# A decoder layer on eight cores: query blocks c and 15-c per core, with keys in absolute order, in place of 256 consecutive queries

## The diff under test

Core c owns the token blocks c and 15-c of 128, each with two halo tokens before it (260 columns in all instead of 258). Keys stand in absolute order, the same for every core. The lower block of every core lies in tiles 0 to 3, so in tiles 7 to 4 only the upper block is computed, and a unit takes two heads of it; in tiles 3 to 0 a unit is one head with both blocks, as before. That makes 56 units instead of 71. The halo unit now has 32 rows, comes first in every tile, and its weights ride in the columns of the product with v, which lets the product of 32 x 512 go. No mask is added to the scores: the scan starts at zero and adds a one at the query's own position. The copy of the carry moves from DVE to POOL. The prologue loads and splits the own tokens, the 128 tokens before each block, and tile 7 apart; all columns u, p and v are made before the loop, v for four blocks instead of three; the squares are summed by a reduction on DVE, not by additions on POOL. In tiles 7 to 4 the eight half jobs are spread over five steps.

```diff
-OWN = S // NCORES
 HALO = 2
-TOK = OWN + HALO
-TW = OWN
+BW = HALO + P
+NBLK = 2
+OWN = NBLK * P
+TOK = NBLK * BW
+NHALO = NBLK * HALO
+TW = 256
...
-HEADS = list(range(NHB))
-UNITS = [(T, h) for T in range(NT - 1, -1, -1)
-         for h in (HEADS if T == NT - 1 else HEADS + [NHB] if T else [0, NHB] + HEADS[1:])]
+PW = FRONT + P
+FIRSTW = NBLK * PW
+HALO_ROWS = NHB * NHALO
+HALF = NT // 2
+HALO_UNIT = ()
+UNITS = [(T, heads) for T in range(NT - 1, -1, -1)
+         for heads in [HALO_UNIT, *([(2 * p, 2 * p + 1) for p in range(NHB // 2)] if T >= HALF else [(h,) for h in range(NHB)])]]
...
-EXTRAS = [("u", 0), ("p", 0), ("p", 1), ("u", 1), ("v", 1), ("v", 2), ("v", 0)]
-VFIRST = 4
-PIECES = [("u", 0), ("p", 0), ("p", 1), ("u", 1), ("v", 0), ("v", 1)]
+X_OWN, X_PREV = NT + 1, NT
+SQ_TILES = (X_OWN, X_PREV, NT - 1)
+EXTRAS = [("p", 0), ("p", 1), ("u", 0), ("u", 1), ("v", 0), ("v", 1)]
+NUP = 4
+W_Q, W_UP, W_CTX, W_K, W_V, W_END = 0, 8, 16, 20, 28, 36
...
+def half_jobs(n):
+    T, s = step_in_tile(n)
+    if not T:
+        return []
+    some = [[0, 1], [2, 3], [4, 5], [6], [7]][s] if T >= HALF else [s] if s < 8 else []
+    return [(4 * (NT - T) + a // 2, a % 2) for a in some]
...
             for q in range(XQ):
-                load_x(NT - 1, q)
+                load_x(X_OWN, q)
                 load_w(2 * q)
                 load_w(2 * q + 1)
-            for w in range(8, 16):
+            for w in range(W_UP, W_CTX):
                 load_w(w)
-            for w in range(16, 24):
+            load_x(X_PREV, 0)
+            load_x(X_PREV, 1)
+            load_w(W_CTX)
+            load_w(W_CTX + 1)
+            load_x(X_PREV, 2)
+            load_x(X_PREV, 3)
+            load_w(W_CTX + 2)
+            load_w(W_CTX + 3)
+            sp.dma_start(m["inv_count"][:], io["inv_count"]).then_inc(count_loaded, 16)
+            load_x(NT - 1, 0)
+            load_x(NT - 1, 1)
+            load_w(W_K)
+            load_w(W_K + 1)
+            load_x(NT - 1, 2)
+            load_x(NT - 1, 3)
+            for w in range(W_K + 2, W_V):
                 load_w(w)
-            load_x(NT - 2, 0)
-            load_x(NT - 2, 1)
-            sp.dma_start(m["halo_mask_f32"][:], io["halo_mask"]).then_inc(hm_loaded, 16)
-            for c in range(3):
-                load_piece(c)
+            sp.dma_start(m["query_at"][:], io["query_at"]).then_inc(at_loaded, 16)
+            sp.dma_start(m["sgu_g"][:], io["sgu_g"].to_broadcast([P, 256])).then_inc(sgug_loaded, 16)
+            for w in range(W_V, W_V + 4):
...
+            def bring_carry(n):
+                if n == 0:
+                    pool.wait_ge(carry_ready, 1)
+                    pool.wait_ge(w_split, W_END)
+                    pool.wait_ge(q_moved, 64)
+                if carry_from(n):
+                    pool.wait_ge(carried, carry_from(n))
+                if n >= RING:
+                    pool.wait_ge(weighted, n - RING + 1)
+                pool.tensor_copy(carry_col(n), carry_of(n)).then_inc(carry_in, 1)
             def weigh(n):
-                T, h = UNITS[n]
                 r, w = rows(n), parts(n)
                 pool.wait_ge(scan_done, n + 1)
-                pool.tensor_copy(m["carry"][0:r, h, 0:w], m["keep"][0:r, n % RING, 0:w, 0]).then_inc(carried, 1)
+                pool.tensor_copy(carry_of(n), m["keep"][0:r, n % RING, 0:w, 0]).then_inc(carried, 1)
                 pool.wait_ge(gate_done, n + 1)
+                pool.wait_ge(carry_in, n + 1)
                 g = m["gate"][0:r, n % RING, 0:w]
                 pool.tensor_tensor(g, m["keep"][0:r, n % RING, 0:w, 1:TW + 1], g, ALU.mult).then_inc(weighted, 1)
...
+            def sum_squares_x(X):
+                i = SQ_TILES.index(X)
+                dve.wait_ge(xsq_done, XQ * (i + 1))
+                if i:
+                    dve.wait_ge(stat_done, i)
+                dve.tensor_reduce(m["x_sum"][:, 0:x_width(X)], x_squares(X)[:].rearrange("p k t -> p t k"), AX_X, ALU.add).then_inc(x_summed, 1)
...
+            def mark_queries(T):
+                if T == NT - 1:
+                    dve.wait_ge(at_loaded, 16)
+                    dve.wait_ge(index_ready, 1)
+                else:
+                    dve.wait_ge(scan_done, FIRST[T])
+                dve.tensor_scalar(m["here"][:], m["key_index"][:], m["query_at"][:, 0, T:T + 1], None, ALU.is_equal)
+                dve.tensor_scalar(m["halo_here"][:], m["key_index"][0:HALO_ROWS], m["query_at"][0:HALO_ROWS, 1, T:T + 1], None, ALU.is_equal).then_inc(here_ready, 1)
...
             def scan(n):
-                T, h = UNITS[n]
+                T, heads = UNITS[n]
                 r, w = rows(n), parts(n)
+                if n == FIRST[T]:
+                    dve.wait_ge(here_ready, NT - T)
                 dve.wait_ge(keep_done, n + 1)
-                if T == NT - 1 or (h == NHB and T == NT - 2):
-                    dve.wait_ge(carry_ready, 1)
-                else:
-                    dve.wait_ge(carried, UNITS.index((T + 1, h)) + 1)
+                dve.wait_ge(carry_in, n + 1)
                 keep = m["keep"][0:r, n % RING]
-                dve.tensor_copy(keep[:, 0:w, TW], m["carry"][0:r, h, 0:w]).then_inc(carry_in, 1)
-                dve.wait_ge(carry_in, n + 1)
-                for b in range(w):
-                    back = keep[:, b][:, ::-1]
-                    s = dve.tensor_tensor_scan(back, back, back, 1.0, ALU.mult, ALU.bypass)
+                start = m["here"] if heads else m["halo_here"]
+                for x in range(w):
+                    back, before = keep[:, x, 0:TW][:, ::-1], keep[:, x, TW:TW + 1]
+                    if heads and T < HALF and part_block(n, x) == 1:
+                        s = dve.tensor_tensor_scan(back, back, back, before, ALU.mult, ALU.bypass)
+                    else:
+                        s = dve.tensor_tensor_scan(back, back, start[:, ::-1], before, ALU.mult, ALU.add)
                 s.then_inc(scan_done, 1)
...
+                if T == NT - 1:
+                    dve.tensor_copy(y_h, y_acc[:, 0:TOK]).then_inc(y_added, 1)
+                elif T == HALF - 1:
+                    dve.wait_ge(y_folded, h + 1)
+                    dve.tensor_copy(y_h[:, 0:BW], y_acc[:, 0:BW])
+                    dve.tensor_tensor(y_h[:, BW:TOK], y_h[:, BW:TOK], y_acc[:, BW:TOK], ALU.add).then_inc(y_added, 1)
                 else:
-                    dst, src, first = m["y_halo"][:, half], y_acc[0:4 * NHB], T == NT - 2
-                if first:
-                    dve.tensor_copy(dst, src).then_inc(y_added, 1)
+                    dve.wait_ge(y_added, sum_index(T + 1, h) + 1)
+                    dve.tensor_tensor(y_h, y_h, y_acc[:, 0:TOK], ALU.add).then_inc(y_added, 1)
...
             def scores(n):
-                T, h = UNITS[n]
-                pe.wait_ge(k_moved, 64 * (2 * (NT - 1 - T) + (2 if h == NHB else h // 4 + 1)))
+                T, heads = UNITS[n]
+                pe.wait_ge(k_moved, 64 * (2 * (NT - 1 - T) + 2))
                 if n == 0:
                     pe.wait_ge(q_moved, 64)
                 if n >= 2:
                     pe.wait_ge(gate_done, n - 1)
                 zz = z[n % 2]
-                if h < NHB:
-                    for b in range(BPT):
-                        out, own = zz[:, b * TW:(b + 1) * TW], slice(HALO + b * P, HALO + (b + 1) * P)
-                        diag = T == NT - 1
-                        pe.matmul(out, m["q_t"][:, h, 0, own], k_t[T % 2][:, h], start=True, stop=False)
-                        mm = pe.matmul(out, m["q_t"][:, h, 1, own], k_t[T % 2][:, h], start=False, stop=not diag)
-                        if diag:
-                            mm = pe.matmul(out, ident_bf, m["mask"][:, b * TW:(b + 1) * TW], start=False, stop=True)
+                if heads:
+                    for x in range(2):
+                        h, b = part_head(n, x), part_block(n, x)
+                        out, own = zz[:, x * TW:(x + 1) * TW], slice(b * BW + HALO, (b + 1) * BW)
+                        for a in range(2):
+                            mm = pe.matmul(out, m["q_t"][:, h, a, own], k_t[T % 2][:, h], start=a == 0, stop=a == 1)
                 else:
-                    out, diag = zz[0:2 * NHB, 0:TW], T == NT - 2
-                    if diag:
+                    if n == 0:
                         pe.wait_ge(q_halo_ready, 2)
-                    for hh in range(NHB):
+                    for h in range(NHB):
                         for a in range(2):
-                            mm = pe.matmul(out, q_halo(hh, a), k_t[T % 2][:, hh], start=hh == a == 0, stop=hh == NHB - 1 and a == 1 and not diag)
-                    if diag:
-                        mm = pe.matmul(out, ident_bf[:, 0:2 * NHB], m["halo_mask"][:], start=False, stop=True)
+                            mm = pe.matmul(zz[0:HALO_ROWS, 0:TW], q_halo(h, a), k_t[T % 2][:, h], start=h == a == 0, stop=h == NHB - 1 and a == 1)
                 mm.then_inc(scores_done, 1)
...
             def turn(r):
```

(112 more changed lines are left out.)

1035 lines of the change are left out of this document (516 added, 519 removed).

## What the kernel has to compute

```python
def stick_breaking_attention(q, k, v):            # 8 heads of 64, 2048 tokens, blocks of 128 queries
    z = einsum(qb, k) * HEAD_DIM ** -0.5
    mask = s_idx[None, :] < t_idx[:, None]        # keys strictly before the query
    log_1m = where(mask, log_sigmoid(-z), 0.0)
    tail = cumsum(log_1m, axis=3, reverse=True) - log_1m
    att = where(mask, exp(log_sigmoid(z) + tail), 0.0)
    return einsum(att, v)

# the layer, D_MODEL 1024, D_FF 2816
h = rmsnorm(x, norm1_g);  proj = h @ w_in         # a_in (u, v), q, k, v, p_in
y_a = chunked_sgu(a_in, ...)                      # gelu, per-head norm, causal product inside chunks of 128
y_b = stick_breaking_attention(q, k, v)
y_c = causal_pool_mixer(p_in, ...)                # trailing means over 2, 4, 8, 16 tokens
y = per-head rmsnorm(concat(y_a, y_b, y_c));  x = x + y @ w_o
h = rmsnorm(x, norm2_g);  z = h @ w_up
zc = conv_b + sum_k pad(z)[:, k:k + S] * conv_w[k]   # causal, width 3: needs two tokens before
x = x + (silu(g) * u) @ w_down;  out = rmsnorm(x)
```

## Where the time went without the edit

| | us |
|---|---|
| time of the kernel, median of 2 runs | 630.39 (630.27 to 630.5) |
| span of the profiled execution, slowest core (core 5) | 619.7 |
| spans of the eight cores | 610.7 to 619.7 |
| PE busy | 580.9 (94%) |
| DVE busy | 412.9 (67%) |
| ACT busy | 322.2 (52%) |
| POOL busy | 330.0 (53%) |
| mean granted TensorE clock, core 5 | 0.979 |

### Profiler output for the unedited kernel

One profiled execution on the slowest core, in us unless ns is written; L12 is line 12 of the kernel. 1 busy time (PEld: TensorE's weight loads), 2 busy tenths in 40 slices (PEclk: granted clock), 3 DMA queues, 4 the chain that ended last, 5 costly groups with the idle time before them and its releaser, 6 DMA issues.

```text
span 619.7 us, 11502 instructions; the slowest of 8 cores (610.7 to 619.7 us)
## 1 busy us (share of the span) xinstructions
PE 580.9 (94%) x4321; PEld 544.3 (88%) x4321; DVE 412.9 (67%) x741; ACT 322.2 (52%) x565; POOL 330.0 (53%) x319
## 2 busy tenths in 40 slices
PE   6897699999999999999999989998999999999995
PEld 6787698897898988989899777898899999999994
DVE  3655568888677686776867588686666776664442
ACT  5653456554464544645444355464767666544440
POOL 5426796665453554535635237463888889700000
PEclk8999799999999999999999988999999999999998
DMA  6889513416043250332303032384587666226501
GB/s 165 253 253 232 131 35 89 125 51 154 19 103 86 59 144 21 103 86 66 105 1 86 28 119 68 115 293 137 183 255 230 207 198 183 115 61 202 184 24 68
DMA packets 34886, 78.02 MB, mean 126 GB/s; under 512 B 5904, under 2 KB 14608, under 8 KB 34704
## 3 DMA queue, kind: packets, MB, share of 16 engines
q1 hardware_dynamic: 34832, 77.30, 42.6%
HBM read 65.34 MB, written 1.05 MB: 107 GB/s over the span
## 4 chain that ended last, share of the span: by engine, by line
PE 56%; DVE 13%; issue 10%; POOL 10%; ACT 5%; DMA 5%; SPq 0%; POOLq 0%; DVEq 0%; ACTq 0%
PE proj L137 7%; PE proj L138 7%; PE proj L139 7%; PE turned L137 5%; PE turned L138 5%; PE turned L139 5%; DVE keep L1179 4%; DMA w_raw<-in_w_qkv 3%; PE turned L1624 3%; PE z L137 2%; PE z L138 2%; PE z L139 2%; POOL gate L682 2%; PE y_acc L1642 2%; POOL w_raw L688 2%
## 5 line engine op out<-in xcount | busy, mean ns | idle before, releaser
L1179 DVE TENSOR_TENSOR_SCAN keep<-keep 128x257 f32<-128x257 f32 (+1 forms) x135 | 104.3, 812 | 2.4
L682 POOL TENSOR_TENSOR gate<-keep,gate 128x512 f32<-128x512 f32 (+1 forms) x71 | 81.4, 1146 | 0.0
L807 POOL TENSOR_TENSOR up_lo<-up_raw,up_hi 128x1024 fp32r<-128x1024 f32 x28 | 67.9, 2435 | 20.9 <-ACT up_hi L1048 20.5
L889 ACT ACTIVATE keep<-z 128x512 f32<-128x512 f32 (+1 forms) x71 | 40.8, 574 | 69.9 <-PE z L1600 58.6
L137 PE MATMUL proj<-x_hi,wkv_hi 128*128 128x256 f32 x256 | 74.7, 292 | 0.0
L138 PE MATMUL proj<-x_lo,wkv_hi 128*128 128x256 f32 x256 | 72.1, 282 | 0.0
L139 PE MATMUL proj<-x_hi,wkv_lo 128*128 128x256 f32 x256 | 72.1, 282 | 0.0
L679 POOL COPY carry<-keep 128x2 f32<-128x2 f32 (+1 forms) x71 | 13.7, 193 | 104.4 <-DVE keep L1179 104.4
L1185 DVE TENSOR_TENSOR att_lo<-turned,att_hi 128x512 fp32r<-128x512 f32 x64 | 43.0, 673 | 16.7 <-ACT att_hi L899 16.6
L138 PE MATMUL turned<-g_lo,wd_hi 128*128 128x256 f32 x176 | 49.5, 281 | 0.0
L139 PE MATMUL turned<-g_hi,wd_lo 128*128 128x256 f32 x176 | 49.5, 281 | 0.0
(11 more groups left out here) (326 smaller groups left out, 1971.7 us busy)
## 6 DMA issues: line engine op xcount, KB each, us to landing
up_raw<-in_w_up SPq DMA_DIRECT2D x30, 512.0 KB, 4.8
wd_raw<-in_w_down SPq DMA_DIRECT2D x16, 704.0 KB, 5.7
k_t<-k_tmp SPq DMA_DIRECT2D x64, 128.0 KB, 2.4
x_raw<-in_x_tiles SPq DMA_DIRECT2D x28, 256.0 KB, 3.9
up_raw_more<-in_w_up SPq DMA_DIRECT2D x14, 512.0 KB, 4.7
w_raw<-in_w_qkv SPq DMA_DIRECT2D x24, 256.0 KB, 5.3
x_tok<-in_x_tokens SPq DMA_DIRECT2D x12, 512.0 KB, 5.0
wo_raw<-in_w_o SPq DMA_DIRECT2D x8, 512.0 KB, 3.9
```

Source lines behind the costliest of these rows:

```text
L682: pool.tensor_tensor(g, m["keep"][0:r, n % RING, 0:w, 1:TW + 1], g, ALU.mult).then_inc(weighted, 1)
L807: pool.tensor_tensor(m["up_lo"][:, i % 4], up_raw(i).rearrange("p (k f) -> p k f", k=KD), m["up_hi"][:, i % 4].bitcast(F32), ALU.subtract) ...
L889: act.activation(m["keep"][0:r, n % RING, 0:w, 0:TW], zz, ACT.Sigmoid, scale=-1.0).then_inc(keep_done, 1)
L1179: s = dve.tensor_tensor_scan(back, back, back, 1.0, ALU.mult, ALU.bypass)
```

## Measured

Change in run time: +4.5%.

The changed kernel is slower. Its median is 650.2 us against 624.92 us for the kernel before in the same comparison, a ratio of 1.0451 with a 95% interval of 1.0395 to 1.0506. Some executions of either kernel have cores at a lower granted clock and take longer: a median counts every run, a ratio only the undisturbed ones, so the two medians divided give a little less. The profiled execution of the changed kernel took 650.45 us, its span on the slowest core (core 2) is 648.7 us, the spans of the eight cores 639.6 to 648.7 us.

The account below looks back on a forecast made before the run. PE was taken to bound the kernel and its attention loop. 630.4 less 24.6 (units), 3.5 (halo), 2 (masks), 2 (tile 0) and 4 (prologue), plus 2 (halo columns, bank waits), gave 596 us, 8 in 10 between 584 and 609.

Parts of the forecast that it names:

- what a unit of attention costs: Attention loop: 0.117 us per matmul of 256 columns, about 1.54 us per unit; 16 of 64 units go, minus 24.6 us.
- about 30 us for one of tiles 7 to 4: Tiles 7 to 4: with the half jobs unchanged, each lasts about 30 us instead of 37.5.
- 2 us for the carry's copy taken from DVE: Tile 0, without projections: DVE sets the pace, and its copy of 0.34 us per unit moves away, minus 2 us.
- that the loop stays bound by PE: Tiles 7 to 4: PE needs about 30 us each; the other engines, DVE first, have under 25 us of work.
- the prologue's net of minus 4 us: Prologue: v columns can fill PE's idle gap, against 24 more matmuls, 2 MB of loads and three DVE reductions; net minus 4.
- The alternative named: Prologue starves PE by 25 us, five-step tiles wait 3 us each for splits and moves: 633 us; slower 0.02.

## Afterwards

### Why the prediction was wrong

The forecast was 596 us, 5% faster; the kernel takes 650.2 us and is 4.5% slower than before (1.0395 to 1.0506 in ratio).

**The main cause.** PE, which sets the time, does less work, and loses more than that by waiting and by the lower clock beside the waits. Its idle time in the span grew from 619.7 - 580.9 = 38.8 to 648.7 - 574.7 = 74.0 us, 35 us more. Half clock (1.2 in place of 2.4 GHz) cost it 9 us of its busy time before and 24 us after, 15.6 us more (the trace's stretches at 1.2 GHz laid over PE's busy time). Its work at full clock fell by 22 us, and 35 + 16 - 22 is the 29 us by which the span grew.

The loss has two parts. The larger one lies in the start, the prologue with the first key tile (tile 7): 107.2 us before, 147.7 after, 40.5 more, of which 20.6 are idle time of PE, 10 the half clock and 10 added work. The rest of the kernel became 11.5 us shorter, where its work at full clock fell by 32 us.

One cause is shown for both: one pair of transposes per tile, which spreads the inverse norms of the coming tile, stands ahead of the projections of its step, and PE waits there seven times, 29.5 us in all. With these transposes alone placed behind the projections the kernel took 636.2 us, 14 us less. From the second tile (tile 6) to the end it then took 489.2 us, 23 less than before the change, about what the forecast had for this part. The start still took 143.8 us there, and no less when the norm for tile 6 was made earlier as well (632.5 us in all). A second cause is shown for the start, three reductions of squares on DVE: with an eighth of their input the kernel took 7.3 us less. Most of the 40.5 us stays open: in no run did tile 6 start before 131.6 us on any core, against 102.1 to 107.4 us before the change. What the traces show there is that the loop now starts as soon as tile 7's k has landed, at 98.7 us, where the kernel before had it at 66.9; what an order with k earlier would give was not measured.

**Right: what a unit of attention costs, and what its removal is worth where PE is kept busy.** The forecast took 0.117 us for a product of 256 columns, 1.54 us for a unit (one head, or in tiles 7 to 4 two, against one tile), 16 of which go, and about 30 us for one of tiles 7 to 4. Tiles 6, 5 and 4 took 96.7 us, 32.2 each, and 92.0 us, 30.7 each, once the transposes stood behind the projections; before it was 116.2. In tile 0 with what follows the saving was larger than forecast, 9.2 us, of which some 3 are clock (0.90 against 0.96). The reason given, 2 us for the carry's copy taken from DVE, is not shown: DVE's busy time there did not fall (37.0 and 38.3 us).

**Wrong: that the loop stays bound by PE.** The forecast compared the other engines' work in a tile (under 25 us) with PE's 30 and took that as enough. The order decides, not the sum. The changed kernel lets POOL make the inverse norm at the end of a step, DVE spread it at the start of the next, and PE transpose it in that same step ahead of the projection. So PE, which runs ahead of the others, stops until scan, carry and product of the step before, and in tile 3 the low part of k too, are through. In tile 3 that is 4.5 us at 278 us of the span, in tile 2 it is 5.5 us, and the projection behind it runs at half clock: in tile 3 its products of 512 columns start every 0.43 us and not every 0.23. The kernel before had these transposes behind the projection and one step later than the spread, and waited once at such a transpose, 1.7 us, in the prologue. Tiles 3 and 2, forecast a little shorter, grew by 16.8 us; with the transposes moved they grew by 9.5.

**Wrong: the prologue's net of minus 4 us.** This is the largest miss of the sum. The prologue grew by 26.6 us, and tile 7 by 13.9 instead of shrinking from 34.9 to 30. The count of matmuls accounts for a good part of the first: 468 against 360, and at the prologue's own pace before (54.69 us for 360) 108 of them cost 16 us. Most of them are the v columns, which the forecast knew to be moved from tile 7. But it expected them to fill PE's idle time there, and the idle time rose from 17.6 to 23.6 us. The order of the chains was not in the sum: tile 7's k, whose moves the kernel before had landed at 66.9 us, 5 us before its first scores, now comes behind the work on the own columns and landed at 98.7 us, and the first scores start at 98.9. Tile 7, with 85 matmuls fewer, then stood still for 15.3 us, 11.2 of them in its first step. The timeline after shows that step's chain:

```profile
98.92 2.43 PE L1757 MATMUL z<-k_t,q_halo 128*32 128x256 f32 x16
...
106.40 0.19 ACT L952 ACTIVATION_READ_ACCUMULATOR x_tok<-x_tok 128x1 f32 x1
...
110.98 0.19 ACT L952 ACTIVATION_READ_ACCUMULATOR x_tok<-x_tok 128x1 f32 x1
...
111.45 0.69 POOL L746 TENSOR_TENSOR rcol<-meansq,minus_half 128x2 f32<-128x2 f32 x1 [7.21 <-DVE meansq L1264]
...
112.18 0.29 DVE L1272 COPY spread<-rcol 128x256 f32<-128x256 f32 x1 [0.81 <-POOL rcol L746]
...
112.53 0.69 PE L1734 MATMUL misc<-ident,spread 128*128 128x128 f32 x2 [11.19 <-DVE spread L1272]
```

Behind the scores at 98.9 us PE has two half jobs (parts of the next tile's projections) to do, but the transposes stand ahead of them: the mean squares of the next tile come from two loads through one place, each waiting for the square before it, behind the moves of k and two gelus.

**What holds the prologue, as far as it was taken apart.** The new kernel's first scores follow the landing of the last move of k within 1.6 us, in it and in all six variants, on every core; in the kernel before 5 to 7 us lie between. With the short reductions k's second half was scaled 4.7 us earlier and the first scores came 4.9 us earlier; with the moves of q put behind the loads of v's weights it was scaled 5.9 us later and they came 6.3 us later.

The three reductions of squares, 4.3, 3.7 and 3.7 us in DVE's order ahead of the weight splits, cost 7.3 us: with one chunk of eight reduced the kernel took 642.9 us. The Trainium skill, VectorE: DVE Perf Modes, Rules for kernel authors, says of `tensor_reduce` on a hot path that it is VectorE's slowest operation and that restructuring is worth a thought; the trace agrees in so far as no single instruction of VectorE in the changed kernel took longer than the 4.27 us of the reduction of 2336 elements. The bytes of the eight loads for the tokens before the own ones and for tile 7 are not it: with a quarter of their columns the kernel took 648.6 us, a ratio of 1.0428 (1.0398 to 1.0458). The queue's order matters through waits of one engine's instructions behind another's: with the moves of q behind the loads of v's weights PE waited 10.0 us for a v weight split behind k's second scaling, and the kernel took 654.5 us. With the last v weights split ahead of that scaling, late transposes and an early norm, PE waited 8.8 us for k instead (632.0 us).

On the slowest cores the shortened reductions gave the shortest prologue, 94.0 us; no changed order was shorter than the changed kernel's 98.9. How the remainder shares out between its chains was not measured; an order that overlaps the chain of k with the own columns' products, as the kernel before does, was not tried.

**The alternative named.** A prologue starved by 25 us, and five-step tiles that wait 3 us each, was given as the strongest way to end slower, with 633 us; slower by over 2% had a chance of 0.02, within 2% one of 0.04. The kind was right and its weight was not. The prologue did grow by 26.6 us, but the match is luck: some 16 of them are the matmuls moved in, by the estimate above, and PE's idle time there grew by 6.0. It left out the half clock (16 us), and looked for the waits at the k and v chains of tiles 7 to 4, while the long ones stand at the transposes, in tile 7 (11.2 and 4.1 us) and in tiles 3 and 2 (4.5 and 5.5 us).

### What to carry to other kernels

When a change cuts work on the engine that sets the time, that engine runs ahead, and a small step that it does for a later stage can become a wait if it stands in the same step in which the others finish it. Put such a step behind the engine's own bulk work, one step later than its input. List these steps and who is last to feed each one before adding up busy times, and price a wait on TensorE at its own length plus the slow matmuls behind it. When products are moved to fill idle time, check that the idle time is not the end of a chain to which the move adds, and ask which chain the next stage's first instruction waits for: here it was that of k, which the new order put last.

### What the runs showed of the hardware

TensorE's clock fell from 2.4 to 1.2 GHz in twelve places of the changed kernel's span and in five before. Eight of the twelve stand at a wait of 2.7 to 11.2 us, and one, in tile 3, came after two waits of 1.5 us (0.21 us from one product of 256 columns to the next instead of 0.12, for 3 us). The mean granted clock was 0.82 in tile 7 and 0.91 in tiles 3 and 2, and 1.00 in tiles 6 to 4, where the longest wait was 1.6 us. The Trainium skill, TensorE: Matmul & The Clock Gate, Why this matters for your kernels, tells to avoid longer idle gaps between bursts of matmuls, since the half rate comes back with them. The trace agrees, with 58 us of the changed kernel's span up to the output projection's end at the lower level against 20 us before.

A reduction that reads its elements a chunk apart took 3.70 us for 2048 elements a partition, 1.8 ns each, and 0.42 us for 256 when only one chunk was read. One with its elements side by side took 1.18 us for 1024, 1.15 ns each. A scan with an addition from a bf16 tile took 0.75 us (median of 64), one without 0.73 us (median of 32), so the addition cost almost nothing; making the tiles it adds took 0.29 and 1.22 us of DVE per key tile.
